# Leaving out TensorE's wait for its own semaphore between the weight groups of a down-projection half

## What was changed

The task of a down-projection group names its four banks differently. The first group of a half (`kg` 0) keeps them under `excl`. Every later group names them under `writes` only. In `_need` the last writer of such a bank is then a task of the same engine and the buffer isn't read, so no wait is made. The other waits of the task stay: for the load of its weights (`wdn`) and for the activations (`aT`) that it reads. Nothing else in the program differs, and the order of instructions on every engine is the same.

```diff
+                    banks = [bn(b_) for b_ in bd]
+
                     S.task("pe", f_dn, reads=[f"wdn{s}"] + [f"aT{4 * kg + kk}" for kk in range(nk)],
-                           excl=[bn(b_) for b_ in bd])
+                           writes=banks if kg else (), excl=() if kg else banks)
```

## What the kernel has to compute

```python
proj = einsum('bsd,dc->bsc', x, w_in)                    # 1024 -> 1536
xp, zg = proj[..., :512], gelu(proj[..., 512:])
pool_out = group_linear(causal_multiscale_pool(xp)) * pool_scale
sgu_out = spatial_gating(zg)                             # u * (W_s layer_norm(v) + b), chunks of 128
mix = concatenate([pool_out, sgu_out]) @ w_out           # 1024 -> 1024
h = layer_norm(alpha * x + mix)
gu = h @ w_gate_up                                       # 1024 -> 2 * 2816
y = layer_norm(alpha * h + (silu(gate) * up) @ w_down)   # 2816 -> 1024: the down projection
```

## Where the time went without the edit

| | |
|---|---|
| median of 3 executions | 2612.87 us (lowest 2612.8, highest 2803.18) |
| profiled execution | 2612.66 us, of which the slowest core's span is 2611.1 us |
| spans of the 8 cores | 2597.6 to 2611.1 us |
| TensorE matmuls busy | 2464.6 us, 94% of the span |
| TensorE weight loads busy | 1120.1 us |
| VectorE busy | 1496.5 us, 57% |
| ScalarE busy | 456.1 us, 17% |
| matmuls of the down projection (L662) | 2816, 639.3 us busy |
| mean granted TensorE clock, core 3 | 0.985 |

### Profiler output for the unedited kernel

How to read it: one execution, slowest core, us unless ns; L and a number is a source line. 1 busy time by engine, 2 the same in 40 slices (tenths; PEclk the granted TensorE clock), 3 DMA queues, 4 the chain that set the end, 5 groups by cost and what they waited for, 6 DMA issues and landing times.

```text
span 2611.1 us, 34527 instructions; the slowest of 8 cores (2597.6 to 2611.1 us)
## 1 busy us (share of the span) xinstructions
PE 2464.6 (94%) x11812; PEld 1120.1 (43%) x11812; DVE 1496.5 (57%) x2378; ACT 456.1 (17%) x721; POOL 160.5 (6%) x304
## 2 busy tenths in 40 slices
PE   3799878899999999999999999999999999999996
PEld 1344333344444444444444444444444444444442
DVE  3554643664737566474856647475564747656443
ACT  1221111111112111121221112122111212212110
POOL 1111101000000000000000000000000000000000
PEclk9899999999999999999999999999999999999998
DMA  9366799553544445354444535344453534444352
GB/s 199 72 113 110 167 216 206 148 178 121 178 137 144 142 141 178 120 172 144 139 141 149 178 113 178 136 139 149 144 178 112 184 125 142 153 140 157 121 195 98
DMA packets 106588, 389.00 MB, mean 149 GB/s; under 512 B 12208, under 2 KB 12464, under 8 KB 103856
## 3 DMA queue, kind: packets, MB, share of 16 engines
q1 hardware_dynamic: 93312, 329.85, 37.5%
q0 software_dynamic: 13104, 56.92, 13.2%
HBM read 392.79 MB, written 50.86 MB: 170 GB/s over the span
## 4 chain that ended last, share of the span: by engine, by line
PE 85%; DMA 7%; DVE 5%; issue 2%; ACT 0%; POOL 0%; DVEq 0%; SPq 0%; POOLq 0%; ACTq 0%
PE ps L662 22%; PE ps L552 21%; PE ps L555 21%; PE ps L490 8%; PE ps L359 4%; PE ps L394 4%; PE ps L463 4%; DMA sb_wdnr<-w_down 2%; DMA sb_wgur<-w_gate_up 2%; DMA scr_gu<-sb_wgur 1%; DMA sb_aT<-sgu_bB 1%; PE ps L527 1%; DMA scr_dn<-sb_wdnr 1%; DVE sb_lnst L229 1%; DVE sb_hr L247 1%
## 5 line engine op out<-in xcount | busy, mean ns | idle before, releaser
L552 PE MATMUL ps<-sb_hT,sb_wgur 128*128 128x512 bf16 x2816 | 670.5, 381 | 30.4 <-DMA sb_wgur<-w_gate_up 19.5
L662 PE MATMUL ps<-sb_wdnr,sb_aT 128*128 128x512 bf16 x2816 | 639.3, 380 | 36.1 <-DMA sb_wdnr<-w_down 19.8
L555 PE MATMUL ps<-sb_hT,sb_wgur 128*128 128x512 bf16 x2816 | 668.4, 380 | 0.0
L552 PEld LDWEIGHTS ps<-sb_hT,sb_wgur 128*128 128x128 bf16 x2816 | 275.6, 98 | 369.1 <-issue 42.6
L662 PEld LDWEIGHTS ps<-sb_wdnr,sb_aT 128*128 128x128 bf16 x2816 | 266.2, 98 | 380.5 <-issue 88.3
L566 DVE SCALAR_TENSOR_TENSOR sb_silr<-sb_silr,ps 128x512 f32<-128x512 f32 x352 | 241.5, 686 | 313.8 <-ACT sb_silr L564 307.8
L555 PEld LDWEIGHTS ps<-sb_hT,sb_wgur 128*128 128x128 bf16 x2816 | 276.6, 98 | 335.7 <-issue 6.1
L674 DVE SCALAR_TENSOR_TENSOR sb_hr<-sb_hr,ps 128x512 f32<-128x512 f32 x128 | 79.3, 682 | 548.4 <-PE ps L662 548.4
L564 ACT ACTIVATE sb_silr<-ps 128x512 f32<-128x512 f32 x352 | 207.8, 594 | 916.8 <-PE ps L555 726.9
L569 DVE SCALAR_TENSOR_TENSOR sb_aT<-sb_silr,ps 128x512 bf16<-128x512 f32 x352 | 242.0, 688 | 63.2 <-DVE sb_silr L566 58.8
L490 PE MATMUL ps<-sb_wout,sb_mixT 128*128 128x512 bf16 x1024 | 236.2, 385 | 5.7 <-DVE sb_mixT L472 5.7
(11 more groups left out here) (51 smaller groups left out, 1020.2 us busy)
## 6 DMA issues: line engine op xcount, KB each, us to landing
sb_wgur<-scr_gu SPq DMA_DIRECT2D x308, 512.0 KB, 4.1
sb_wdnr<-scr_dn SPq DMA_DIRECT2D x140, 512.0 KB, 3.8
sb_hr<-x SPq DMA_DIRECT2D x64, 512.0 KB, 5.3
out<-sb_hr SPq DMA_DIRECT2D x64, 512.0 KB, 2.9
sb_wgur<-w_gate_up POOLq DMA_DIRECT2D x44, 512.0 KB, 7.6
sb_xT<-xT POOLq DMA_DIRECT2D x16, 1024.0 KB, 9.9
scr_gu<-sb_wgur SPq DMA_DIRECT2D x22, 512.0 KB, 7.3
sb_wdnr<-w_down POOLq DMA_DIRECT2D x20, 512.0 KB, 7.3
```

The source lines that it names most:

```text
L552: ins = t.matmul(ps[:, bg, :], lhsT=wgur[:, s, k, 0:128], rhs=hT[:, k, :], start=(k == 0), stop=(k == 7))
L555: ins = t.matmul(ps[:, bu, :], lhsT=wgur[:, s, k, 128:256], rhs=hT[:, k, :], start=(k == 0), stop=(k == 7))
L662: ins = t.matmul(ps[:, bd[b], :], lhsT=aT[:, k, b * 128:(b + 1) * 128], rhs=wdnr[:, s, kk, :], start=(k == 0), stop=(k == NJ - 1))
```

## Measured

Change in run time: -1.2%.

| | before | changed |
|---|---|---|
| profiled execution | 2612.66 us | 2582.67 us |
| span of its slowest core (core 3 in both) | 2611.1 us | 2581.1 us |
| median of 4 executions | 2617.42 us | 2582.86 us (2582.4 to 2587.04) |
| ratio of the times | | 0.9877, 95% interval 0.985 to 0.9905 |
| period of a steady tile | 153.03 us | 151.17 us |

The period is the time between the starts of the down stage of tiles 2 and 14, divided by 12.

A forecast was written before the change was run, and what follows sets the result against it. It took TensorE alone to bound a steady tile. Saving 27.5 us from 88 stops plus 1.0 in the first tiles, less 0.5 for late loads, gave 28.0: 2612.7 to 2584.7 us, range 2578 to 2592, forecast chance 0.86.

The forecast's parts named there:

- The stop, 0.313 us, read from starts and not from idle time: Down-stage group ends: each unfinished wait loses 0.313 us, 0.163 of hidden matmul latency plus 0.150 of restart.
- Six stops in a steady tile, ten in the last, none behind transposes: Tiles 2 to 15: 78 plus 10 group ends at 0.313 us, 27.5 us saved; 60 groups behind transposes give 0.
- The load's wait that remains costs nothing: First matmul of each down group: a load's wait that is already satisfied adds no 0.150 us restart.
- Half of it: Rival, chance 0.05: only 0.163 us per stop returns, the 0.150 belonging to the load's wait; 14.3 us saved, 2598.3 us.
- the estimate by the figures of the Trainium skill: Down-stage group ends: by the skill's matmul latency and pitch alone, 163 ns each, 14.3 us for 88.
- Tiles 0 and 1: 1.0 us of at most 3.8: First two tiles, 12 group ends: saving mostly returns as longer load waits; bounds 0 and 3.8 us, 1.0 taken.
- The sign that went with this term: First two tiles: TensorE's waits for `w_down` loads rise by up to 3 us.
- Late loads in steady tiles: 0.5 us: Tiles 2 to 15, 28 loads of c6 and c7: late ones cost 0 to 6 us, 0.5 taken.
- The prediction's list of signs: Trace signs for right, half or wrong; a wait for a down load before L662 in steady tiles counted as wrong.
- The clock stays: Steady tiles: granted clock stays 1.00 without stops; the rival, slower by a denied full clock, had chance 0.04.

The follow-up runs named there:

- e1: Wait left out in the first half of the columns only, otherwise the kernel before: ratio to it 0.9958, median 2606.4 us, period 152.41 us.
- e3: Kernel before with a task, a signal and a wait for every row block (4 matmuls) of the down projection: ratio 1.0575, median 2768.64 us.
- e6: Kernel before, waits kept, with transposes split: four ahead of each of eight groups instead of eight ahead of four; ratio 0.997, median 2610.82 us.
- e2: Changed kernel with all 160 waits back, but for the signal of the group before the last: ratio to the kernel before 0.9887, period 151.17 us.
- e4: Changed kernel with a task and signal for every row block of the down projection, without the waits: 2588.01 us beside 2617.09 of the kernel before.
- e7: Kernel before with a ring of two slots for the down weights instead of three: ratio 1.0312 (1.028 to 1.0344).

## Looking back

### Why the prediction was right

It said 2584.7 us, and 2582.86 were measured, 1.1% and 1.2% less than before. That the times agree to 2 us is in part luck, since the ratio stands for 32 us less with an interval of 25 to 39; the period of a steady tile is the sharper test.

- **The stop, 0.313 us, read from starts and not from idle time.** Right. The idle column gave 10.8 us where 22.3 came back in the twelve periods, because half of each stop lay under the modelled end of the last matmul. The Trainium skill (Trainium Kernel Development and Optimization, Performance Expectations) calls matmul busy time a bad metric for how close a kernel is to roofline, because matmuls are pipelined; the trace agrees, 152.13 of 153.00 us were busy and 1.2% of the period could still go. e1, e3 and the two kernels put the stop at 0.31 from 4 to 38 stops a tile. Of what the 0.150 us consist (the way of the signal, the restart of the engine) no run tells.
- **Six stops in a steady tile, ten in the last, none behind transposes.** Right: period 151.17 against a forecast of 151.12. e6 shows that the transposes are cover by their length and nothing else.
- **The load's wait that remains costs nothing.** Right, argued from c6 and shown by the changed kernel's own stream, where each group still waits for its load and starts at the pitch; e2 shows the same of 160 satisfied waits for TensorE's own semaphore. "Half of it" (14.3 us) fell with it. So did the estimate by the figures of the Trainium skill (TensorE: Matmul & The Clock Gate, Single matmul latency and Back-to-back issue gap), 163 ns a stop: both its figures agree with the rows, the 0.150 us of restart come on top.
- **Tiles 0 and 1: 1.0 us of at most 3.8.** Inside its bounds, and not to be told from 0. Over the six cores with complete records the two tiles took 356.1 us on average before and 354.3, 354.9 and 354.2 in three executions of the changed kernel, but 356.7 in e2 and in e4, whose streams have no stops either. Single cores differ by more than that, 351.6 to 361.5. The sign that went with this term did not come: the waits for `w_down` were to rise by up to 3 us, and they are 18.5 us against 19.8 on core 3, 17.0 against 17.3 on average over the eight cores.
- **Late loads in steady tiles: 0.5 us.** About right in size. None came on core 3; core 0 of the same execution had one of 1.1 us ahead of c7, one of the two loads that the prediction called the tightest, and two other executions of the changed kernel had one of 0.7 us on one core and of 0.2 us on two. The margin was read from the wrong median: the 3.8 and 4.1 us are over all long loads, while those of c6 and c7 land in 3.1 to 3.9 us in both kernels (medians of each core), against the 5.18 us that two groups leave; the late one on core 0 took 6.0. The prediction's list of signs counts such a row against it; here it cost 1.1 us on one core of eight. e7 shows what less room costs.
- **The clock stays.** Right: 1.00 in the steady windows, from no stop to 38 a tile. The limit that the Trainium skill names for dense work (TensorE: Matmul & The Clock Gate, Part 1) does not show in these profiles, in which TensorE has no gap for 151 us of 151.
- The other 2 us between forecast and profiled pair are not the change's: on core 3, 2.6 us came before the first group that it touches, and 1.6 went in the last tile's gate-up.

### What to carry to other kernels

Look for waits of an engine on its own semaphore: a dependency tracker that counts an accumulating write as a read makes them, and on TensorE each unfinished one costs a fixed 0.31 us here, half of which no idle column shows. Price it by the starts of matmuls against the pitch of a free stream, count how many ends have other work as cover, and look in the same trace for a border with waits that are satisfied. Before expecting the whole sum, check which of these ends a load decides anyway.

### What the runs showed that was not expected

With the ring of four slots a good part of the gain in the opening tiles lies in the pace of the matmuls and not in less waiting: with the same transfers spread over shorter waits the mean granted clock of the second tile's down stage was 0.97 in place of 0.91, and 3.5 of the 7.3 us between the two stages are matmuls at the clock's lower level. No run holds the clock fixed, so this is an account of the time and not a proof of its cause. And the cover of a stop is exact: one matmul of 0.216 us or four transposes of 0.224 us take just their length from it (0.098 and 0.089 us left, by the starts).
